# Attention scores issued for two steps at once, in a hybrid attention and retention layer on eight cores

## The chip, the cores and the metric

The kernel runs on all 8 cores of one Trainium2 chip. Each core works on its own share of the tokens and exchanges nothing with the others. The metric is the device time of the slowest core, in microseconds. The engines are named as in the profile: PE is TensorE (PEld its weight loads), ACT is ScalarE, DVE is VectorE, POOL is GpSimd, SP is SyncE.

## The reference, cut to what matters

One layer with two branches on the same modulated, normalised input `h`: differential attention and retention. Both are projected, gated, added, projected again and normalised. The change touches the attention alone:

```python
def _diff_attention(q, k, v, lam):
    ...
        s = jnp.einsum('bqhmd,bkhmd->bmhqk', qblk.astype(F32), kf) * scale
        p = jax.nn.softmax(s, axis=-1)
        w = p[:, 0] - lam * p[:, 1]
        return jnp.einsum('bhqk,bkhd->bqhd', w, vf)
```

There are 8 heads. Each has two maps `m` of 64 query and key dimensions, and values of 128 dimensions. A core has 512 context tokens (two requests of 256, which see only themselves), and 1024 latent queries that see 256 cached and 2048 latent keys.

## The kernel before

The program is written out engine by engine, with semaphores between them, in five stages: set-up, normalisation and transposes (`pe_ln`), attention (`pe_attn`), retention (`pe_ret`) and the output (`pe_out`). Inside a stage each engine runs its instructions in the order in which the Python loop writes them; a program-wide meeting of all engines stands between stages. The change is in the attention stage, in `pe_attn`, which writes PE's order.

**Steps.** A head is cut into 6 groups of 256 queries, and a group into steps of 256 keys: `GROUP_STEPS = (1, 1, 9, 9, 9, 9)`, so 38 steps a head and 304 in all. `gs` numbers them through the whole stage. I number a head's steps 0 to 37; since 38 is even, a head's step has the parity of its `gs`. The last steps of the groups are 0, 1, 10, 19, 28 and 37. For a step `gs`

- `scores` (matmuls at L740) makes four matmuls of 64 rows by 128 columns over 256 queries: two blocks of keys, two maps. They fill one of two pairs of PSUM banks, by `gs % 2`, and wait until the exponential of step `gs - 2` has read that pair (`s.ex`);
- ACT turns the pair into `E[gs % 3]` in one instruction of 1024 columns (L813, a wait on `s.sc` ahead of it);
- `products` (L759) waits for that exponential, then makes eight matmuls of 129 columns with `E` as weights. They add into PSUM banks 4 and 5 through a group. Column 129 of the values is 1, which gives the sums of the softmax.

After the last step of a group DVE reads banks 4 and 5 (`fin`, L913 to L924), and the first `products` of the next group waits for its last read (`s.o_rd`).

**Filling.** `plan_attention` spreads the projections of head `h + 1` over the steps of head `h`: 16 units, each cut into 8 parts of some 512 columns (L723, or L720 for values). A step gets 3 parts (2 in steps 8 and 18), a last step 6 (5 in steps 28 and 37). Head 7 has none left to fill with. A unit is read out of its bank by DVE, with ACT (`gate`, a tanh at L802) for the three units `z` and POOL for the rotations. `turn` (L769, two transposes of 128 columns) transposes a finished group 3 steps or so later, in one of the same two banks 6 and 7.

**Order around the change.** Ahead of the loop stand `scores` of steps 0 and 1. Behind `products` of a step `gs` stands `scores` of step `gs + 2`, and behind that the parts and the transposes that the plan put at `gs`. ACT runs exponential by exponential, with the tanh of a `z` unit that was finished at step `gs - 1` behind the exponential of `gs`.

Of the kernel before, what the change touches and what calls it, by code (L numbers as in the profile page):

```python
# [340 lines left out]
def meet(eng, s, ph, me):  # L341

    eng.sem_inc(s.end[ph, me], 1)  # L343
    for other in ENGS:
        if other != me:
            eng.wait_ge(s.end[ph, other], 1)
# [331 lines left out]
def p2_steps():  # L678
    gs = 0
    for h in range(8):  # L680
        for g in range(6):
            for kp in range(GROUP_STEPS[g]):
                yield h, g, kp, gs
                gs += 1


def keys2(t, h, g, kp, j):

    i = h % 2
    if g < 2:  # L690
        c = g * 2 + j
        return t.kT[i][:, c * 128:(c + 1) * 128], t.vS[i][:, c, 0:129]
    if kp == 0:
        return t.ckT[:, h, j * 128:(j + 1) * 128], t.cvb[:, j, h, 0:129]
    c = 4 + (kp - 1) * 2 + j
    return t.kT[i][:, c * 128:(c + 1) * 128], t.vS[i][:, c, 0:129]
# [5 lines left out]
def pe_attn(nc, d, t, s):  # L702
    pe = nc.tensor
    PS = t.PS

    def part(h, kind, a, x):
        i = h % 2
        b = PLAN2.bank[h, kind, a]
        W = t.WA[i]
        c0 = WCOL[kind]  # L710
        if x == 0:
            if PLAN2.free[h, kind, a]:
                pe.wait_ge(s.u_dve, PLAN2.free[h, kind, a])
            if (kind, a) == HEAD_UNITS[0]:
                pe.wait_ge((s.wa_ld0, s.wa_ld1)[i], 16 * (h // 2 + 1))
        if kind == "v":
            t4 = x // 2
            tt = a * 4 + t4
            for kt in range(x % 2 * 4, x % 2 * 4 + 4):
                ins = pe.matmul(PS[:, b, t4 * 128:(t4 + 1) * 128], lhsT=t.hT[:, kt, tt * 128:(tt + 1) * 128],  # L720
                                rhs=W[:, kt, c0:c0 + 128], start=(kt == 0), stop=(kt == 7))
        else:
            ins = pe.matmul(PS[:, b, :], lhsT=W[:, x, c0:c0 + 128], rhs=t.hT[:, x, a * 512:(a + 1) * 512],  # L723
                            start=(x == 0), stop=(x == 7))
        if x == PARTS - 1:
            ins.then_inc(s.u_pe, 1)

    def scores(h, g, kp, gs):
        i = h % 2
        q0 = g * 256  # L730
        if g == 0:
            pe.wait_ge(s.u_dve, max(U2[h, "k", 0], U2[h, "q", 0]) + 1)
        if g == 2 and kp == 0:
            pe.wait_ge(s.rope_add, 6 * (h + 1))
        if gs >= 2:
            pe.wait_ge(s.ex, gs - 1)
        for j in range(2):
            kap, _ = keys2(t, h, g, kp, j)
            for m in range(2):
                ins = pe.matmul(PS[:, (gs % 2) * 2 + m, j * 256:(j + 1) * 256], lhsT=kap[64 * m:64 * m + 64, :],  # L740
                                rhs=t.qT[i][64 * m:64 * m + 64, q0:q0 + 256], start=True, stop=True)
        ins.then_inc(s.sc, 1)

    def products(h, g, kp, gs):
        gi = h * 6 + g
        if g == 0:
            pe.wait_ge(s.u_dve, U2[h, "v", 0] + 1)
        if g == 2 and kp == 1:
            pe.wait_ge(s.u_dve, U2[h, "v", 4] + 1)
        if kp == 0 and gi:  # L750
            pe.wait_ge(s.o_rd, 5 * gi)
        pe.wait_ge(s.ex, gs + 1)
        E = t.E[gs % 3]
        last = kp == GROUP_STEPS[g] - 1
        for j in range(2):
            _, vap = keys2(t, h, g, kp, j)
            for qt in range(2):
                for m in range(2):
                    ins = pe.matmul(PS[:, 4 + qt, m * 256:m * 256 + 129],  # L759
                                    lhsT=E[:, m, j, qt * 128:(qt + 1) * 128], rhs=vap,  # L760
                                    start=(kp == 0 and j == 0 and m == 0), stop=(last and j == 1), skip_group_check=True)
        ins.then_inc(s.av, 1)

    def turn(gi):
        b = PLAN2.bank["tr", gi]
        pe.wait_ge(s.u_dve, PLAN2.free["tr", gi])
        pe.wait_ge(s.on, 2 * gi + 2)
        for qt in range(2):
            ins = pe.matmul(PS[:, b, qt * 128:(qt + 1) * 128], lhsT=t.on[gi % 3][:, qt, :], rhs=t.identb,  # L769
                            start=True, stop=True)  # L770
        ins.then_inc(s.u_pe, 1)

    for h, kind, a in PLAN2.first:
        for x in range(PARTS):
            part(h, kind, a, x)
    steps = list(p2_steps())
    scores(*steps[0])
    scores(*steps[1])
    for h, g, kp, gs in steps:
        products(h, g, kp, gs)  # L780
        if gs + 2 < len(steps):
            scores(*steps[gs + 2])
        for ev in PLAN2.post[gs]:
            if ev[0] == "u":
                part(*ev[1:])
            elif ev[0] == "tr":
                turn(ev[1])
    pe.drain()
    meet(pe, s, 2, "pe")
# [726 lines left out]
def build_program():  # L1516
    nc = bass.Bass("TRN2", target_bir_lowering=False)
    d = declare_io(nc)
    t = alloc_tiles(nc)
    s = alloc_sems(nc)  # L1520
    for stage in (pe_setup, pe_ln, pe_attn, pe_ret, pe_out):
        stage(nc, d, t, s)
    for stage in (act_setup, act_ln, act_attn, act_ret, act_out):
        stage(nc, d, t, s)
    for stage in (dve_setup, dve_ln, dve_attn, dve_ret, dve_out):
        stage(nc, d, t, s)
    for stage in (pool_setup, pool_ln, pool_attn, pool_ret, pool_out):
        stage(nc, d, t, s)
    for stage in (sp_setup, sp_ln, sp_attn, sp_ret, sp_out):
        stage(nc, d, t, s)  # L1530
    return nc
# [139 lines left out]
```

## Time and profile before

| | us |
|---|---|
| median of 3 runs (1359.26 to 1360.1) | 1359.94 |
| profiled execution, its own time | 1357.5 |
| its span on the slowest core (core 6) | 1356.3 |
| spans of the eight cores | 1344.8 to 1356.3 |
| PE busy | 1047.6 (77%) |
| DVE busy | 587.1 (43%) |
| ACT busy | 573.6 (42%) |
| POOL busy | 324.9 (24%) |

The attention loop's first `products` starts at 252.0 us of the span and its last at 778.8. The profile page gives sums over the whole span, which mixes five stages; the stage is read from the timeline, where each row has a start, a length, the engine, the source line, and in brackets how long the engine had idled before it and what ended that. A row of several matmuls is as long as from the start of the first to the modelled end of the last, and ends overlap the next row's start; so the time that a block takes on PE is read from start to start.

### The profile page before, as it was taken

To read this page: it belongs to the slowest core of one execution; us is meant where nothing else is said; L and a number is where in the kernel's file an instruction comes from. 1 tells how busy PE (TensorE), PEld (TensorE's weight loads), DVE (VectorE), ACT (ScalarE), POOL (GpSimd) and SP (SyncE) were. 2 spreads that over 40 slices of the span, in tenths; PEclk is the share of its full clock that TensorE was granted. 3 is DMA by queue.
4 is the path that set the end of the run, shared out by engine and by line. 5 is a ranking of instruction groups with operands and counts; after the bars stand their busy time and mean duration, and the time that the engine had idled before them with its cause. 6 is when DMAs were issued, how large, how long until landed. Compare 5 with 4: busy or idle time off the path is not lost.

```text
span 1356.3 us, 26138 instructions; the slowest of 8 cores (1344.8 to 1356.3 us)
## 1 busy us (share of the span) xinstructions
PE 1047.6 (77%) x9136; PEld 650.7 (48%) x9224; DVE 587.1 (43%) x1591; ACT 573.6 (42%) x840; POOL 324.9 (24%) x446
## 2 busy tenths in 40 slices
PE   1344346599999999999998789988998289999950
PEld 0033224265656565656565466666666234444420
DVE  0045524445454545454544224444444312112697
ACT  0034421565656565656566734544555212222112
POOL 4300013223232323232321011222211312221233
PEclk9555569799999999999998989999999589999985
DMA  8923341102020202020003001111110273421253
GB/s 150 141 67 115 126 115 31 19 17 33 18 32 17 33 18 32 17 32 18 2 17 48 1 10 27 28 26 26 29 26 5 54 117 51 62 33 30 94 155 124
DMA packets 47270, 67.73 MB, mean 50 GB/s; under 512 B 3876, under 2 KB 37414, under 8 KB 46758
## 3 DMA queue, kind: packets, MB, share of 16 engines
q0 software_dynamic: 33024, 31.46, 16.3%
q1 hardware_dynamic: 14120, 34.61, 7.7%
q8 instruction: 77, 1.26, 0.4%
q14 instruction: 49, 0.40, 0.1%
HBM read 85.98 MB, written 11.53 MB: 72 GB/s over the span
## 4 chain that ended last, share of the span: by engine, by line
PE 59%; DVE 15%; issue 9%; ACT 6%; DMA 6%; POOL 3%; SPq 1%; DVEq 1%; ACTq 0%; POOLq 0%
PE PS L1367 12%; PE PS L759 10%; PE PS L723 9%; PE PS L1120 7%; PE PS L740 6%; PE PS L720 4%; PE PS L1125 3%; DVE s_Z L1445 2%; DMA s_XT<-xs 2%; ACT s_E L813 2%; DMA s_wm<-w_mod 1%; ACT s_XN L536 1%; DVE s_oa L920 1%; DVE s_st6b L1448 1%; DMA s_WG<-wg 1%
## 5 line engine op out<-in xcount | busy, mean ns | idle before, releaser
L813 ACT ACTIVATE s_E<-PS 128x1024 bf16<-128x1024 f32 x304 | 308.3, 1024 | 182.9 <-PE PS L740 182.7
L759 PE MATMUL PS<-s_vS,s_E 128*128 128x129 bf16 x2176 | 171.1, 222 | 34.9 <-ACT s_E L813 28.5
L723 PE MATMUL PS<-s_hT,s_WA 128*128 128x512 bf16 x644 | 178.3, 386 | 19.6 <-POOLq L343 11.5
L759 PEld LDWEIGHTS PS<-s_vS,s_E 128*128 128x128 bf16 x2176 | 142.5, 99 | 84.8 <-issue 51.1
L1120 PE MATMUL PS<-s_WR,s_hT 128*128 128x256 bf16 (+1 forms) x1280 | 141.6, 266 | 8.0 <-ACT s_qpl L1209 6.8
L1120 PEld LDWEIGHTS PS<-s_WR,s_hT 128*128 128x128 bf16 x1280 | 115.0, 99 | 22.8 <-issue 9.1
L740 PE MATMUL PS<-s_qT,s_kT 64*128 64x256 bf16 x1088 | 107.5, 277 | 0.0
L1367 PE MATMUL PS<-s_hT,s_WG 128*128 128x512 bf16 x376 | 87.9, 384 | 16.6 <-DMA s_WG<-wg 16.2
L723 PEld LDWEIGHTS PS<-s_hT,s_WA 128*128 128x128 bf16 x704 | 55.0, 98 | 88.1 <-issue 55.2
L1000 POOL TENSOR_TENSOR s_ss<-s_ss,s_eps 128x2 f32<-128x2 f32 x48 | 9.6, 200 | 343.5 <-DVE s_o L924 343.4
L720 PE MATMUL PS<-s_WA,s_hT 128*128 128x128 bf16 x1280 | 87.6, 220 | 1.1 <-DVE s_tza L898 1.1
L566 PE MATMUL PS<-s_ident,s_XN 128*128 128x128 f32 x160 | 38.5, 423 | 58.1 <-ACT s_XN L536 58.1
L720 PEld LDWEIGHTS PS<-s_WA,s_hT 128*128 128x128 bf16 x1280 | 72.7, 98 | 18.8 <-issue 17.8
L972 POOL TENSOR_TENSOR s_rs<-s_rs,s_ropeS 128x512 f32<-128x512 f32 x48 | 61.0, 1271 | 43.5 <-DVE s_rs L906 43.2
L1424 DVE SCALAR_TENSOR_TENSOR s_ta<-s_ta,PS 128x512 f32<-128x512 f32 x24 | 16.5, 688 | 125.9 <-PE PS L1367 125.9
L1392 ACT ACTIVATE s_ta<-PS,s_bgTh 128x512 f32<-128x512 f32 x24 | 16.5, 688 | 123.5 <-PE PS L1367 123.5
L1367 PEld LDWEIGHTS PS<-s_hT,s_WG 128*128 128x128 bf16 x384 | 37.9, 99 | 62.6 <-issue 18.6
L1489 POOL TENSOR_TENSOR s_mT<-s_ta,s_tr 128x512 bf16<-128x512 f32 x24 | 30.3, 1262 | 142.6 <-DVE s_tr L1428 142.6
L566 PEld LDWEIGHTS PS<-s_ident,s_XN 128*128 128x128 f32 x160 | 31.5, 222 | 66.2 <-issue 66.2
L405 PE MATMUL PS<-s_wm,s_silT 128*2 128x512 bf16 x48 | 18.6, 558 | 49.3 <-DVE s_silT L425 25.5
L1258 DVE TENSOR_TENSOR s_kd<-PS,s_kdcol 128x256 bf16<-128x256 f32 x48 | 20.3, 423 | 81.3 <-PE PS L1120 81.3
L1379 PE MATMUL PS<-s_WO,s_mT 128*128 128x512 bf16 x188 | 46.2, 407 | 10.4 <-DVE s_Z L1441 7.5
(175 smaller groups left out, 1603.8 us busy)
## 6 DMA issues: line engine op xcount, KB each, us to landing
s_XT<-xs SPq DMA_DIRECT2D x32, 512.0 KB, 4.3
s_WA<-wa POOLq DMA_DIRECT2D x8, 1024.0 KB, 10.4
s_WG<-wg POOLq DMA_DIRECT2D x8, 1024.0 KB, 9.0
s_wm<-w_mod POOLq DMA_DIRECT2D x48, 128.0 KB, 7.4
s_WR<-wr POOLq DMA_DIRECT2D x8, 768.0 KB, 7.7
y<-s_Y SPq DMA_DIRECT2D x12, 512.0 KB, 5.3
nk<-s_stage_k SPq DMA_DIRECT2D x8, 256.0 KB, 2.0
nv<-s_stage_v SPq DMA_DIRECT2D x8, 256.0 KB, 2.0
```

What stands on the lines that cost most here:

```text
L566: ins = pe.transpose(t.PS[:, kt, tt * 128:(tt + 1) * 128], t.XN[g % 3][:, kt * 128:(kt + 1) * 128], t.ident)
L720: ins = pe.matmul(PS[:, b, t4 * 128:(t4 + 1) * 128], lhsT=t.hT[:, kt, tt * 128:(tt + 1) * 128], rhs=W[:, kt, c0:c0 + 128], start=(kt == 0) ...
L723: ins = pe.matmul(PS[:, b, :], lhsT=W[:, x, c0:c0 + 128], rhs=t.hT[:, x, a * 512:(a + 1) * 512], start=(x == 0), stop=(x == 7))
L740: ins = pe.matmul(PS[:, (gs % 2) * 2 + m, j * 256:(j + 1) * 256], lhsT=kap[64 * m:64 * m + 64, :], rhs=t.qT[i][64 * m:64 * m + 64, q0:q0 + ...
L759: ins = pe.matmul(PS[:, 4 + qt, m * 256:m * 256 + 129], lhsT=E[:, m, j, qt * 128:(qt + 1) * 128], rhs=vap, start=(kp == 0 and j == 0 and m ...
L813: act.activation(out=t.E[gs % 3], in_=PS[:, b:b + 2, :].rearrange("p m (j q) -> p m j q", j=2), func=AF.Exp, scale=0.125).then_inc(s.ex, 1)
L972: pool.tensor_tensor(out=t.rs[ri % 2], in0=t.rs[ri % 2], in1=t.ropeS[:, (a - 1) * 512:a * 512], op=ALU.mult).then_inc(s.rope_m, 1)
L1120: ins = pe.matmul(PS[:, b, t2 * 256:t2 * 256 + 256 - c0], lhsT=t.hT[:, kt, tt * 128:(tt + 1) * 128], rhs=t.WR[i][:, kt, c0:256], start=(kt ...
L1125: ins = pe.matmul(PS[:, b, :], lhsT=t.WR[i][:, kt, 256:384], rhs=t.hT[:, kt, a * 512:(a + 1) * 512], start=(kt == 0), stop=(kt == 7))
L1367: ins = pe.matmul(PS[:, b, :], lhsT=W[:, kt, q * 128:(q + 1) * 128], rhs=src[:, kt, tok], start=(kt == 0), stop=(kt == 7))
L1379: ins = pe.matmul(PS[:, n % 8, :], lhsT=t.mT[:, kt, tt * 128:(tt + 1) * 128], rhs=t.WO[:, kt, hf * 512:(hf + 1) * 512], start=(kt == 0), s ...
L1489: pool.tensor_tensor(out=t.mT[:, j, tg * 512:(tg + 1) * 512], in0=t.ta[n % 2], in1=t.tr[n % 2], op=ALU.add).then_inc(s.g_m, 1)
```

## The change

`scores` is no longer issued behind every step's `products`. Behind the `products` of an odd step `gs` stand now both `scores(gs + 1)` and `scores(gs + 2)`; behind those of an even step stand none. Nothing else is edited: semaphores, buffers, the plan of parts and the orders of the other engines are the same.

```diff
@@ -778,8 +778,10 @@
     scores(*steps[1])
     for h, g, kp, gs in steps:
         products(h, g, kp, gs)
-        if gs + 2 < len(steps):
-            scores(*steps[gs + 2])
+        if gs % 2 == 1:
+            for nxt in (gs + 1, gs + 2):
+                if nxt < len(steps):
+                    scores(*steps[nxt])
         for ev in PLAN2.post[gs]:
             if ev[0] == "u":
                 part(*ev[1:])
```

Where it moves instructions, on PE. First steps 11 to 13 of head 0, before; L759 is `products`, L740 `scores`, L723 parts of the next head's projections, and the three numbers behind `s_E` stand for the three buffers of exponentials:

```order
L759 MATMUL PS<-s_cvb_91,s_E_80_122 128x129 x8
L740 MATMUL PS<-s_qT_72_114,s_kT_74_116 128x256 x4
L723 MATMUL PS<-s_hT_43,s_WA_50_92 128x512 x3
L759 MATMUL PS<-s_vS_76_118,s_E_78_120 128x129 x8
L740 MATMUL PS<-s_qT_72_114,s_kT_74_116 128x256 x4
L723 MATMUL PS<-s_hT_43,s_WA_50_92 128x512 x3
L759 MATMUL PS<-s_vS_76_118,s_E_79_121 128x129 x8
```

The same three steps in the changed kernel:

```order
L759 MATMUL PS<-s_cvb_91,s_E_80_122 128x129 x8
L740 MATMUL PS<-s_qT_72_114,s_kT_74_116 128x256 x8
L723 MATMUL PS<-s_hT_43,s_WA_50_92 128x512 x3
L759 MATMUL PS<-s_vS_76_118,s_E_78_120 128x129 x8
L723 MATMUL PS<-s_hT_43,s_WA_50_92 128x512 x3
L759 MATMUL PS<-s_vS_76_118,s_E_79_121 128x129 x8
```

The scores of step 12, which stood one step earlier (behind the products of step 10), now stand with those of step 13 behind the products of step 11, directly in the step before the one that uses them.

Second, PE at the end of a group, steps 9 to 11 of head 0, before:

```order
L759 MATMUL PS<-s_vS_76_118,s_E_78_120 128x129 x8
L740 MATMUL PS<-s_qT_72_114,s_ckT_90 128x256 x4
L723 MATMUL PS<-s_hT_43,s_WA_50_92 128x512 x3
L759 MATMUL PS<-s_vS_76_118,s_E_79_121 128x129 x8
L740 MATMUL PS<-s_qT_72_114,s_kT_74_116 128x256 x4
L723 MATMUL PS<-s_hT_43,s_WA_50_92 128x512 x6
L759 MATMUL PS<-s_cvb_91,s_E_80_122 128x129 x8
```

The same place in the changed kernel:

```order
L759 MATMUL PS<-s_vS_76_118,s_E_78_120 128x129 x8
L740 MATMUL PS<-s_qT_72_114,s_kT_74_116 128x256 x4
L740 MATMUL PS<-s_qT_72_114,s_ckT_90 128x256 x4
L723 MATMUL PS<-s_hT_43,s_WA_50_92 128x512 x3
L759 MATMUL PS<-s_vS_76_118,s_E_79_121 128x129 x8
L723 MATMUL PS<-s_hT_43,s_WA_50_92 128x512 x6
L759 MATMUL PS<-s_cvb_91,s_E_80_122 128x129 x8
```

Between the products of step 10, the last of its group, and those of step 11, which wait for DVE, six parts are left where there were a step's scores and six parts.

Third, PE in head 7, where there are no parts, steps 6 to 8, before:

```order
L759 MATMUL PS<-s_vS_77_119,s_E_80_122 128x129 x8
L740 MATMUL PS<-s_qT_73_115,s_kT_75_117 128x256 x4
L759 MATMUL PS<-s_vS_77_119,s_E_78_120 128x129 x8
L740 MATMUL PS<-s_qT_73_115,s_kT_75_117 128x256 x4
L759 MATMUL PS<-s_vS_77_119,s_E_79_121 128x129 x8
```

and in the changed kernel:

```order
L759 MATMUL PS<-s_vS_77_119,s_E_80_122 128x129 x8
L759 MATMUL PS<-s_vS_77_119,s_E_78_120 128x129 x8
L740 MATMUL PS<-s_qT_73_115,s_kT_75_117 128x256 x8
L759 MATMUL PS<-s_vS_77_119,s_E_79_121 128x129 x8
```

Two steps' products follow each other with nothing between them, and two steps' scores stand behind the second.

## Rows read from the trace of the kernel before

**Rows 1.** Page, part 1: busy time, share of span, instructions, by engine.

```profile
PE 1047.6 (77%) x9136; PEld 650.7 (48%) x9224; DVE 587.1 (43%) x1591; ACT 573.6 (42%) x840; POOL 324.9 (24%) x446
```

**Rows 2.** Windows of heads 0 to 6, then head 7: stretch, length, busy, clock, DMA.

```profile
262.00:728.00 466.00, 433.83 (x4904) 272.69 (x4957) 233.00 (x689) 277.38 (x284) 145.28 (x168) 1.00 0.10 21
728.00:779.00 51.00, 37.88 (x445) 24.20 (x446) 15.23 (x63) 36.28 (x37) 6.64 (x13) 0.90 0.24 32
```

**Rows 3.** Timeline of PE and ACT, step 12 of head 3, step 13's start.

```profile
480.10 0.62 PE L759 MATMUL PS<-s_vS,s_E 128*128 128x129 bf16 x8
480.65 0.39 PE L740 MATMUL PS<-s_qT,s_kT 64*128 64x256 bf16 x4
480.98 0.82 PE L723 MATMUL PS<-s_hT,s_WA 128*128 128x512 bf16 x3
481.63 0.62 PE L759 MATMUL PS<-s_vS,s_E 128*128 128x129 bf16 x8
...
481.20 1.02 ACT L813 ACTIVATE s_E<-PS 128x1024 bf16<-128x1024 f32 x1 [0.51 <-PE PS L740]
```

**Rows 4.** Waits of PE in heads 0 to 6 (262 to 728): total, times, longest.

```profile
PE PS L759 <- DVE s_oa L920: 11.9, 21, 0.9
PE PS L769 <- DVE s_r L907: 8.8, 7, 1.5
PE PS L759 <- ACT s_E L813: 2.4, 8, 0.6
```

**Rows 5.** Timeline in head 7: two exponentials, the second alone, products.

```profile
738.75 1.94 ACT L813 ACTIVATE s_E<-PS 128x1024 bf16<-128x1024 f32 x2 [0.49 <-PE PS L740]
...
739.67 1.02 ACT L813 ACTIVATE s_E<-PS 128x1024 bf16<-128x1024 f32 x1
...
739.92 0.62 PE L759 MATMUL PS<-s_vS,s_E 128*128 128x129 bf16 x8 [0.44 <-ACT s_E L813]
```

**Rows 6.** Timeline of PE ahead of the loop: 128-column matmuls, two steps' scores.

```profile
221.26 5.52 PE L720 MATMUL PS<-s_WA,s_hT 128*128 128x128 bf16 x96 [1.12 <-DVE s_tza L898]
...
230.17 0.61 PE L740 MATMUL PS<-s_qT,s_kT 64*128 64x256 bf16 x8
```

**Rows 7.** Timeline of PE, head 3: products of steps 10, 11, 19 and 20.

```profile
476.06 0.62 PE L759 MATMUL PS<-s_vS,s_E 128*128 128x129 bf16 x8
...
478.57 0.61 PE L759 MATMUL PS<-s_cvb,s_E 128*128 128x129 bf16 x8 [0.17 <-issue]
...
490.90 0.62 PE L759 MATMUL PS<-s_vS,s_E 128*128 128x129 bf16 x8
...
494.23 0.61 PE L759 MATMUL PS<-s_cvb,s_E 128*128 128x129 bf16 x8 [0.94 <-DVE s_oa L920]
```

**Rows 8.** Timeline of PE, head 3: the transposes of step 2.

```profile
464.39 0.27 PE L769 MATMUL PS<-s_identb,s_on 128*128 128x128 bf16 x2 [1.26 <-DVE s_r L907]
```

**Rows 9.** Timeline of ACT, step 35 of head 6: tanh of a gate, next exponentials.

```profile
722.72 0.60 ACT L802 ACTIVATE s_tmpz<-PS 128x512 f32<-128x512 f32 x1 [1.26 <-PE PS L723]
...
723.21 1.93 ACT L813 ACTIVATE s_E<-PS 128x1024 bf16<-128x1024 f32 x2
```

**Rows 10.** Timeline of PE, head 7: products of steps 1, 11, 29 and 37.

```profile
729.53 0.62 PE L759 MATMUL PS<-s_vS,s_E 128*128 128x129 bf16 x8 [1.57 <-DVE s_oa L920]
...
745.61 0.61 PE L759 MATMUL PS<-s_cvb,s_E 128*128 128x129 bf16 x8 [1.57 <-DVE s_oa L920]
...
768.74 0.88 PE L759 MATMUL PS<-s_cvb,s_E 128*128 128x129 bf16 x8 [1.57 <-DVE s_oa L920]
...
778.75 0.61 PE L759 MATMUL PS<-s_vS,s_E 128*128 128x129 bf16 x8 [0.60 <-ACT s_E L813]
```

**Rows 11.** Windows in head 7, columns as in rows 2: around falls of the clock.

```profile
728.00:731.40 3.40, 0.94 (x12) 0.58 (x12) 3.25 (x13) 1.91 (x3) 2.88 (x5) 1.00 0.06 2
731.40:738.20 6.80, 6.16 (x50) 4.17 (x51) 3.45 (x15) 3.27 (x4) 1.09 (x3) 0.50 1.12 133
765.50:768.90 3.40, 1.50 (x21) 0.88 (x20) 1.83 (x9) 2.61 (x3) 0.00 (x0) 1.00 0.00 0
```

## The prediction

> **What bounds the kernel now.** I read the page's busy times first: PE is busy 77% of the span, no other engine above 43% [rows 1]. That is an average over five stages, so I took windows of the stage that the change touches. Through heads 0 to 6 PE is busy 433.8 of 466 us at the full granted clock of 1.00 (2.4 GHz), ACT 277.4 [rows 2]: PE is the bound there, and what its timeline needs from start to start is the price. In head 7, which has no parts to fill with, PE is busy 37.9 of 51 us and ACT 36.3: neither is full, so a chain between the two decides.
>
> The timeline of one plain step in head 3 [rows 3] reads, start to start: products 0.55 us, scores 0.33, three parts 0.65, together 1.53. The exponential that these scores feed starts 0.55 after the scores start (480.65 to 481.20) and takes 1.02. It is not needed at 481.63 but a step later, at 483.17. So before the change an exponential has a whole step of slack, and the waits of PE confirm it: in seven heads `products` waited for ACT 8 times, 2.4 us in all, against 11.9 us for DVE's reads at group ends and 8.8 us for the transposes' bank [rows 4].
>
> **What the change does to a plain pair.** Call the odd step o. Before, a pair of steps is 2 x 1.53 = 3.07. Now PE runs products(o), scores(o+1), scores(o+2), parts, products(o+1), parts, products(o+2).
>
> What it removes: one switch into the 64-row matmuls and one out of them, in each pair. Matmuls of 128 columns follow each other at 5.52 / 96 = 0.057 us or a little less [rows 6], so eight products should take 0.45, and the scores start 0.55 behind their start: 0.10 for the way in. Eight scores' matmuls in one block last 0.61 where four last 0.39 [rows 6, 3], so a second step's scores cost 0.22 in the same block, against 0.33 when they stand alone: 0.11 for the way out. Saved: 0.21 a pair, if PE is what decides. The Trainium skill has a rule that names this mechanism (TensorEngine Tiling, Tiling Modes, Key Properties): changing the tiling mode drains the TensorE. The trace agrees, at some 0.1 us a change; a sum by that rule alone would be the first rival below.
>
> What it adds: scores(o+1) used to be issued behind products(o-1) and now stands behind products(o), right ahead of the step that needs it. From the start of products(o): the scores start at 0.55, the exponential at 0.55 + 0.55 = 1.10, and ends at 2.12. The hand-over from there to the products is read in head 7: the exponential of 738.75 ends at 739.77, and the products that waited start at 739.92, 0.15 later [rows 5]. So products(o+1) cannot start before 2.27. PE has by then the products 0.55, two scores' blocks 0.33 + 0.22, and three parts 0.65: 1.75. A wait of **0.52** is new, and behind it in PE's queue stand the parts of o+1, products(o+2) and the next two scores; DVE and POOL wait for those parts and have slack (43% and 24% busy). Then products(o+1) take 0.45 (no switch behind them) and its parts 0.65, so products(o+2) would start at 2.27 + 1.10 = 3.37. Its exponential can start 0.92 behind the one before it [rows 5], at 2.02, ends at 3.04, and lets products start at 3.19: covered. The pair takes **3.37 against 3.07, +0.30**: the wait of 0.52 less the 0.21 saved.
>
> **The 19 pairs of a head, 0 to 6**, named by their odd step:
> - Ten plain pairs (3, 5, 11, 13, 15, 21, 25, 29, 31, 33), some with a `turn` of 0.11 in both kernels: +0.30 each, +3.0.
> - Pairs 7 and 17, with 2 parts in the even step: before 3.07 - 0.22 = 2.85. Now the even step has 0.45 + 0.43 = 0.88, less than the 0.92 between two exponentials, so 2.27 + 0.92 = 3.19. At most +0.34 each; a `turn` hides in the wait of pair 7, so I take +0.6 for both.
> - Pairs 23 and 35: the odd step finishes a `z` unit, and its tanh comes between the two exponentials, which moves the second by 0.49 [rows 9], to products at 3.68. +0.6 for pair 23; in pair 35 the kernel before already waits for it once (the 8 waits of [rows 4]), so +0.2.
> - Pairs 9 and 27, whose even step is the last of its group. Products of the next step wait for DVE's reads: 478.57 - 476.06 = 2.51 from products to products [rows 7], whatever PE does in between. Before: 1.53 + 2.51 = 4.04. Now 2.27 + 2.51 = 4.78. The moved scores used to lie in that wait. About +0.7 each, +1.4.
> - Pair 19, odd step last: 494.23 - 490.90 = 3.33, DVE again (it copies the `k` unit first) [rows 7]. Both scores hide in it, and the even step is 1.10 and not 1.53: **-0.45**.
> - Pair 1: the transposes of step 2 wait 1.26 for DVE [rows 8], so its scores cost nothing before either: 0. Pair 37: both steps end groups, 2.51 each in both kernels: 0.
>
> Sum: 3.0 + 0.6 + 0.8 + 1.4 - 0.45 = 5.35 a head, **+37.5 us** for seven.
>
> **Head 7.** Without parts a plain pair is now 3.19 (the two exponentials in a row behind one pair of scores). Before, exponential, products and scores of each parity form a loop of 1.02 + 0.15 + 0.55 + 0.55 = 2.27 for two steps. From products of step 1: step 2 at 2.51 (DVE), step 3 at 3.19, step 9 at 12.76, step 10 at 15.03, step 11 at 17.54, step 19 at 30.30, step 21 at 33.49, step 27 at 43.06, step 28 at 45.33, step 29 at 47.84, step 37 at 60.60. Before, the same way took 778.75 - 729.53 = 49.22 [rows 10]. **+11.4 us**.
>
> **The clock.** After a stretch with PE busy 0.94 of 3.4 us, and again after 1.50 of 3.4, the granted clock fell to 0.50 (1.2 GHz) for some microseconds, in which PE was busy 6.16 of 6.80 [rows 11]. In the changed head 7 a plain pair has PE busy about 1.8 of 3.19 us, and around steps 0, 10 and 28 much less, so I expect some four falls of one or two pairs each where there were two. A row of eight products lasts 0.88 in such a fall and not 0.62 [rows 10], to 1.0 over all of it; with slower scores ahead of the exponential a pair loses some 0.65. My walk is at full clock, the row of before holds its two falls: 4 x 1 to 2 x 0.65 = 2.6 to 5.2, I take **+4**. In heads 0 to 6 PE stays busy over 80% in plain pairs, and I add nothing.
>
> Retention and output stages are not touched and start later as a whole. Nothing of the weight loads moves: they are released once a head, and land long before use.
>
> Sum: 37.5 + 11.4 + 4 = 52.9, say +53. The profiled execution took 1357.5, the median shown is 2.4 above it; on the median that is 1360 + 53 = **1413 us**.
>
> **Rivals.**
> - *The exponentials stay covered, and only the switches count (faster).* Then a pair saves 0.21: 133 pairs in heads 0 to 6 give -28; head 7 would still lose 11. 1360 - 28 + 11 = 1343. It decides if PE has 1.72 us of work (0.55 + 1.02 + 0.15) between the start of the scores and products(o+1). With three parts it has 0.55 + 0.65 = 1.20, and it would take six. For it: the drains are in the rows. Against it: only 6 of 38 steps have five or six parts, and those wait for DVE. Chance 0.03.
> - *The other waits absorb more.* The 20.7 us for DVE in heads 0 to 6 [rows 4] shrink when PE comes later. I counted them as fixed from products to products; if all of them shrank away as well, +53 would be +33, 1393. Chance 0.12. Against it: they hang on DVE work that starts when PE is done, so they move along.
> - *The clock falls in heads 0 to 6 too.* Around the transposes of step 2 the scores move out and PE idles near 1.8 us, and 0.5 follow in the next pair. Once a head for 6.8 us at half the clock, as at 731.4, PE loses 3.4: +24, 1437. Against it: the clock stayed at 1.00 there with idle times of 1.26 to 1.5. Chance 0.12.
> - *No change.* If issue order did not matter because PE's queue ran ahead. The order of PE is fixed and the scores of o+1 stand behind products(o). Chance 0.01.
>
> **Numbers.** My forecast (+40 to +65) has 0.72. The range runs from the case of absorbed waits to that of the clock, 1393 to 1437; outside lie the faster rival and half of what is beyond each end. A measurement of this kernel can tell about 0.2% from no change. Faster by over that 0.03, within 0.01, slower 0.96.
>
> **What would show it.** In the changed profile: waits of L759 for ACT's L813 in heads 0 to 6 of about 0.5 us some 100 times (50 to 60 us in all, where they were 2.4); in a plain pair products at 0, 2.27 and 3.37; eight scores in one row of 0.61; 4.78 over pair 9; 3.19 in head 7, whose 49.2 become 61 to 66; the stages behind as long as now. Wrong would be: products(o+1) at 1.75 (covered), an exponential that starts only behind both scores (2.49), or a clock under 1.00 between 262 and the end of head 6.

## The result

| | before | changed |
|---|---|---|
| median of 3 runs | 1359.94 us (1359.26 to 1360.1) | 1414.31 us (1413.77 to 1415.16) |
| profiled execution, its own time | 1357.5 | 1414.31 |
| slowest core's span | 1356.3 (core 6) | 1413.3 (core 7) |

The ratio is 1.040 (95% interval 1.038 to 1.043): slower by 54 us, where 53 were forecast. In the second series of experiments the changed kernel took 1413.7 against 1359.4 us, ratio 1.038 (1.033 to 1.043). A few executions of these kernels ran 3 to 7% longer, with a lower granted clock on the four cores of one die; the ratios leave them out, and the medians, which keep them, move by under 1 us for it.

**Where the time is.** From the timeline of each core I took the starts of `products` (every eighth matmul of L759) and cut the span at those of head 0's step 0, of head 7's steps 0 and 1, and of the last step. Medians of eight cores:

| | before | changed | difference |
|---|---|---|---|
| heads 0 to 6 (266 steps) | 475.0 us | 509.8 us | +34.8 |
| head 7, step 1 to step 37 | 49.1 | 68.6 | +19.5 |
| last products to the end of the span | 574.7 | 577.3 | +2.6 |

The last line is within what cores differ by (573.4 to 577.5 before), and in the kernels below it lies between 574.5 and 577.0; I put nothing down to it. The rest is in the two lines that the prediction named. The three lines add up to 56.9, as the two profiled spans differ (57.0) and not as the medians do (54.4): the profiled execution of before was 2.4 under its median.

### The profile page after: what moved, and what is told of

It reads as the page before. It is cut to its first block, busy times and chain, and to the rows that moved or that the text cites. A ratio compares the mean times of both kernels' runs of the same rounds, so it can differ in the third digit from the quotient of the medians.

```text
span 1413.3 us, 26226 instructions; the slowest of 8 cores (1401.9 to 1413.3 us)
## 1 busy us (share of the span) xinstructions
PE 1057.9 (75%) x9224; PEld 664.4 (47%) x9224; DVE 586.6 (42%) x1591; ACT 560.9 (40%) x840; POOL 324.4 (23%) x446
## 4 chain that ended last, share of the span: by engine, by line
PE 51%; DVE 14%; ACT 14%; issue 11%; DMA 6%; POOL 3%; SPq 1%; DVEq 1%; ACTq 0%; POOLq 0%
PE PS L1369 12%; PE PS L759 11%; ACT s_E L815 10%; PE PS L1122 7%; PE PS L723 5%; PE PS L740 4%; PE PS L1127 3%; PE PS L720 2%; DVE s_Z L1447 2%; DMA s_XT<-xs 2%; DMA s_wm<-w_mod 1%; DVE s_oa L922 1%; ACT s_XN L536 1%; DVE s_st6b L1450 1%; DVE s_st L487 1%
## 5 line engine op out<-in xcount | busy, mean ns | idle before, releaser
L815 ACT ACTIVATE s_E<-PS 128x1024 bf16<-128x1024 f32 x304 | 296.9, 1021 | 273.1 <-PE PS L740 273.1
L759 PE MATMUL PS<-s_vS,s_E 128*128 128x129 bf16 x2176 | 176.6, 227 | 84.6 <-ACT s_E L815 77.1
L759 PEld LDWEIGHTS PS<-s_vS,s_E 128*128 128x128 bf16 x2176 | 140.4, 101 | 161.0 <-issue 147.5
L723 PE MATMUL PS<-s_hT,s_WA 128*128 128x512 bf16 x704 | 192.7, 386 | 14.3 <-POOLq L343 12.2
L1369 PE MATMUL PS<-s_hT,s_WG 128*128 128x512 bf16 x384 | 88.6, 385 | 15.2 <-DMA s_WG<-wg 15.2
L723 PEld LDWEIGHTS PS<-s_hT,s_WA 128*128 128x128 bf16 x704 | 58.4, 99 | 72.7 <-issue 40.4
L740 PE MATMUL PS<-s_qT,s_kT 64*128 64x256 bf16 x1088 | 90.7, 284 | 0.0
L720 PEld LDWEIGHTS PS<-s_WA,s_hT 128*128 128x128 bf16 x1280 | 74.1, 98 | 11.5 <-issue 10.4
L405 PE MATMUL PS<-s_wm,s_silT 128*2 128x512 bf16 x48 | 20.5, 603 | 49.5 <-DVE s_silT L425 28.1
L1127 PE MATMUL PS<-s_hT,s_WR 128*128 128x512 bf16 x192 | 45.0, 378 | 12.6 <-ACT s_onr L1226 12.1
```

The lines of the kernel that those rows point to most:

```text
L759: ins = pe.matmul(PS[:, 4 + qt, m * 256:m * 256 + 129], lhsT=E[:, m, j, qt * 128:(qt + 1) * 128], rhs=vap, start=(kp == 0 and j == 0 and m ...
L815: act.activation(out=t.E[gs % 3], in_=PS[:, b:b + 2, :].rearrange("p m (j q) -> p m j q", j=2), func=AF.Exp, scale=0.125).then_inc(s.ex, 1)
L1127: ins = pe.matmul(PS[:, b, :], lhsT=t.WR[i][:, kt, 256:384], rhs=t.hT[:, kt, a * 512:(a + 1) * 512], start=(kt == 0), stop=(kt == 7))
L1369: ins = pe.matmul(PS[:, b, :], lhsT=W[:, kt, q * 128:(q + 1) * 128], rhs=src[:, kt, tok], start=(kt == 0), stop=(kt == 7))
```

## The profile after

The page of the changed kernel, part 1 (busy time, share of the span, instructions), and two lines of part 5 (the group, then busy, mean ns, and idle time before it with its releasers):

```profile
PE 1057.9 (75%) x9224; PEld 664.4 (47%) x9224; DVE 586.6 (42%) x1591; ACT 560.9 (40%) x840; POOL 324.4 (23%) x446
...
L815 ACT ACTIVATE s_E<-PS 128x1024 bf16<-128x1024 f32 x304 | 296.9, 1021 | 273.1 <-PE PS L740 273.1
L759 PE MATMUL PS<-s_vS,s_E 128*128 128x129 bf16 x2176 | 176.6, 227 | 84.6 <-ACT s_E L815 77.1
```

The exponential is now L815 (two lines longer a file). No engine does more work than in [rows 1]: the busy times are within some 2% (the trace of before lacks 88 of PE's 9224 matmul records). What grew is idle time: ACT idled 273 us for scores, PE now 77 us for exponentials.

Waits of PE from 262 us to the end of head 6 (total, times, longest), which answer to [rows 4]:

```profile
PE PS L759 <- ACT s_E L815: 39.2, 117, 0.6
PE PS L759 <- DVE s_oa L922: 19.0, 28, 0.9
PE PS L769 <- DVE s_r L909: 10.2, 7, 1.7
```

The wait for ACT went from 8 times and 2.4 us to 117 times and 39.2 us: some 16 or 17 in each of seven heads, that is in the pairs whose odd step does not end a group. DVE's line grew from 11.9 to 19.0: the scores that used to lie in the waits at even group ends.

Timeline of PE over plain pairs, and of ACT for the two exponentials of the first pair (the second row of ACT is the second exponential alone), which answer to [rows 3]:

```profile
504.90 0.62 PE L759 MATMUL PS<-s_vS,s_E 128*128 128x129 bf16 x8
505.45 0.61 PE L740 MATMUL PS<-s_qT,s_kT 64*128 64x256 bf16 x8
505.99 0.82 PE L723 MATMUL PS<-s_hT,s_WA 128*128 128x512 bf16 x3
507.17 0.62 PE L759 MATMUL PS<-s_vS,s_E 128*128 128x129 bf16 x8 [0.35 <-ACT s_E L815]
507.62 0.81 PE L723 MATMUL PS<-s_hT,s_WA 128*128 128x512 bf16 x3
508.27 0.62 PE L759 MATMUL PS<-s_vS,s_E 128*128 128x129 bf16 x8
...
506.00 1.94 ACT L815 ACTIVATE s_E<-PS 128x1024 bf16<-128x1024 f32 x2 [1.63 <-PE PS L740]
...
506.92 1.02 ACT L815 ACTIVATE s_E<-PS 128x1024 bf16<-128x1024 f32 x1
```

Read it as the sum did. Scores start 0.55 behind the products, the first exponential 0.55 later, 1.02 long, and the products 0.15 behind its end: 507.17 - 504.90 = 2.27. The even step is 508.27 - 507.17 = 1.10. The pair takes 3.37. Eight scores take 0.54 to the next row's start, where twice four took 0.66, and the products without scores behind them 0.45. The new idle time shows as 0.35 in brackets: it is counted from the modelled end of the last part, 0.17 behind the point at which the next matmul could have started. The 0.52 of the sum is the same wait, from start to start.

Head 7, timeline of PE at the full clock, then at half of it:

```profile
778.25 0.62 PE L759 MATMUL PS<-s_vS,s_E 128*128 128x129 bf16 x8 [1.11 <-ACT s_E L815]
779.16 0.61 PE L759 MATMUL PS<-s_vS,s_E 128*128 128x129 bf16 x8 [0.30 <-ACT s_E L815]
779.71 0.61 PE L740 MATMUL PS<-s_qT,s_kT 64*128 64x256 bf16 x8
781.43 0.62 PE L759 MATMUL PS<-s_vS,s_E 128*128 128x129 bf16 x8 [1.11 <-ACT s_E L815]
...
789.38 1.94 PE L759 MATMUL PS<-s_vS,s_E 128*128 128x129 bf16 x16 [1.11 <-ACT s_E L815]
791.25 1.04 PE L740 MATMUL PS<-s_qT,s_kT 64*128 64x256 bf16 x8
792.22 0.39 PE L769 MATMUL PS<-s_identb,s_on 128*128 128x128 bf16 x2
793.18 1.94 PE L759 MATMUL PS<-s_vS,s_E 128*128 128x129 bf16 x16 [0.57 <-ACT s_E L815]
```

A pair is 781.43 - 778.25 = 3.18 at full clock and 793.18 - 789.38 = 3.80 at half. Windows of the same core: heads 0 to 6, head 7 from the products of step 1 to those of step 37, and three stretches of it (stretch, length, busy PE, PEld, DVE, ACT, POOL, granted clock, DMA), which answer to [rows 2, 11]:

```profile
262.00:755.00 493.00, 423.10 (x4879) 273.48 (x4880) 231.42 (x684) 260.47 (x278) 146.69 (x169) 1.00 0.10 20
767.90:836.60 68.70, 47.25 (x444) 32.65 (x444) 13.79 (x57) 34.88 (x36) 5.34 (x11) 0.65 0.16 24
768.00:775.00 7.00, 5.29 (x44) 3.52 (x43) 4.68 (x20) 3.04 (x4) 2.68 (x5) 0.52 1.14 164
775.00:788.00 13.00, 6.94 (x98) 5.10 (x98) 2.33 (x10) 6.65 (x7) 0.43 (x2) 1.00 0.23 35
788.00:815.00 27.00, 20.79 (x178) 14.41 (x172) 3.78 (x15) 13.57 (x14) 1.34 (x3) 0.51 0.01 1
```

Heads 0 to 6 keep the clock at 1.00, as before. Head 7 has 0.65 in the mean, 0.90 before: after a stretch with PE busy 6.94 of 13 us it fell and stayed at 0.50 for 27 us. Three of eight cores had it at 0.50 for 37 to 41 us on end, over more than half of the head. The same stretch of head 7 on the cores with the least and the most time at half the clock, core 2 and core 3:

```profile
764.40:831.00 66.60, 43.20 (x445) 29.95 (x446) 13.73 (x57) 34.89 (x36) 5.35 (x11) 0.75 0.18 25
...
761.00:830.80 69.80, 48.41 (x444) 33.64 (x445) 13.74 (x57) 34.88 (x36) 5.34 (x11) 0.61 0.16 24
```

## The experiments

The theory: the changed order has only 1.20 us of PE work between the start of a step's scores and its products, and the exponential needs 1.72. The rivals to it: the blocks themselves cost PE time; the loss is that of cover at group ends; the hand-over to head 7, or its clock, is the cause of what is lost there. Each series ran beside the kernel before (1357.9 us median with e1, e2, e3 and e4, 1359.4 with the others). Heads 0 to 6 and head 7 are given as in the table above, and each edit is against the changed kernel unless the text says otherwise.

### e1_pair_first

```diff
+        if gs % 2 == 1:
+            for nxt in (gs + 1, gs + 2):
+                if nxt < len(steps):
+                    scores(*steps[nxt])
         products(h, g, kp, gs)
-        if gs % 2 == 1:
-            for nxt in (gs + 1, gs + 2):
-                if nxt < len(steps):
-                    scores(*steps[nxt])
```

> Both steps' scores are kept in one block, but the block stands ahead of products(o) and not behind them; everything else is the changed kernel. Theory (the change costs because the exponential of o+1 has only 1.20 us of PE work to hide behind, where it needs 0.55 + 1.02 + 0.15 = 1.72): from the scores' start PE now has the block 0.55 with its ways in and out, products 0.45 and three parts 0.65 ahead of products(o+1), about 1.75, so the new wait goes and the saved switches count: a plain pair 2.85 instead of 3.37 (3.07 before), group ends 0.3 to 0.4 shorter than before since both scores lie in DVE's wait; head 7 pairs 2.64 (2.27 before), limited by the two exponentials in a row. In all 1335 to 1348. Rival 1 (eight scores in one block, or products without scores behind them, cost time on PE itself): stays above 1395. Rival 2 (what was lost are the scores as cover at group ends alone): about 1404.

Measured: 1345.5 us, ratio 0.991 (0.989 to 0.992), **0.9% faster than the kernel before**. Heads 0 to 6: 461.2; head 7: 47.8. Its timeline of PE in head 3, from the scores of steps 14 and 15 to the products of step 14, and ACT:

```profile
477.48 0.61 PE L740 MATMUL PS<-s_qT,s_kT 64*128 64x256 bf16 x8
478.02 0.63 PE L759 MATMUL PS<-s_vS,s_E 128*128 128x129 bf16 x8
478.49 0.81 PE L723 MATMUL PS<-s_hT,s_WA 128*128 128x512 bf16 x3
479.20 0.62 PE L759 MATMUL PS<-s_vS,s_E 128*128 128x129 bf16 x8
...
478.03 1.94 ACT L815 ACTIVATE s_E<-PS 128x1024 bf16<-128x1024 f32 x2 [1.03 <-PE PS L740]
```

From scores to products(o+1) are 479.20 - 477.48 = 1.72, exactly the chain of the exponential; parts that should take 0.65 take 0.71, so 0.06 is still exposed. A plain pair without transposes (5 or 15) is 2.91 from products to products, against 3.37 and, before, 3.07. The same block of eight, with 0.45 us of products moved to its other side, turns a loss of 35 us in heads 0 to 6 into a gain of 14. The block does not cost time on PE, and if only the cover at group ends had come back, some 10 us in pairs 9 and 27, the time would have stayed at 1404.

### e2_pair_heads_0_6

```diff
-        if gs % 2 == 1:
-            for nxt in (gs + 1, gs + 2):
-                if nxt < len(steps):
-                    scores(*steps[nxt])
+        if h < 7 and gs % 2 == 1:
+            scores(*steps[gs + 1])
+            scores(*steps[gs + 2])
+        elif h == 7 and gs + 2 < len(steps):
+            scores(*steps[gs + 2])
```

> The change in heads 0 to 6 alone; head 7 issues its scores step by step, as the kernel before. Splits the 54 us. From the trace of the changed kernel: heads 0 to 6 +35, head 7 +19 to 20. Expected 1360 + 35 = 1395 (1393 to 1398), head 7 back at 49 us from products of step 1 to those of step 37. If head 7's loss comes from something that heads 0 to 6 hand over (late DVE, a clock already low), it stays above 1405.

Measured: 1393.0 us, ratio 1.026 (1.024 to 1.028), +35.1. Heads 0 to 6: 509.8; head 7: 49.0. The two losses add up and are independent: head 7 takes nothing over from the heads ahead of it.

### e3_half_exp and its control, e3b_before_half_exp

```diff
-        act.activation(out=t.E[gs % 3], in_=PS[:, b:b + 2, :].rearrange("p m (j q) -> p m j q", j=2),
+        n_j = 2 if gs < 3 else 1
+        act.activation(out=t.E[gs % 3][:, :, 0:n_j, :],
+                       in_=PS[:, b:b + 2, 0:n_j * 256].rearrange("p m (j q) -> p m j q", j=n_j),
```

The same edit in the changed kernel and in the kernel before.

> The changed kernel, with each exponential from step 3 on cut to the first 256 of its 512 key-query columns per map (512 columns in the instruction, not 1024); the other half of E keeps old values. Leaves out half the softmax's exponentials; PE's work is the same. Theory: the chain from the scores' start to the products is 0.55 + 0.6 + 0.15 = 1.30 against 1.20 us of cover, so products(o+1) start at 1.85 and not 2.27, a plain pair 2.95, gate pairs near that too: 16 pairs x 0.42 x 7 = -47, gate pairs another -4, head 7 -15 to -25. In all 1335 to 1350. Rival (time of PE's own order): only the 20 us of head 7 go, 1392 or more.

> The control of e3_half_exp: the kernel before with the same cut of the exponentials (leaves out the same half of them from step 3 on). Theory (exponentials are covered in its heads 0 to 6): they stay at 472 to 475 us, head 7 falls from 49 to 42 to 45; in all 1348 to 1354, so that with short exponentials the changed order is no slower than the old one in heads 0 to 6 (465 against 472 or more). Rival (the exponentials bound the kernel before too): heads 0 to 6 under 466, and the changed order stays behind by tens of us.

Measured: the changed order 1351.9 us, ratio 0.996 (0.994 to 0.997); the old order 1348.0, ratio 0.990 (0.985 to 0.994). Heads 0 to 6: 465.2 against 471.4; head 7: 52.5 against 41.8. The page of the first, part 5 (301 of the 304 exponentials are halved), and its timeline of PE at a plain pair:

```profile
L816 ACT ACTIVATE s_E<-PS 128x512 bf16<-128x512 f32 (+1 forms) x304 | 168.5, 599 | 335.4 <-PE PS L740 335.4
...
475.86 0.61 PE L759 MATMUL PS<-s_cvb,s_E 128*128 128x129 bf16 x8 [0.61 <-DVE s_oa L924]
476.40 0.61 PE L740 MATMUL PS<-s_qT,s_kT 64*128 64x256 bf16 x8
476.95 0.82 PE L723 MATMUL PS<-s_hT,s_WA 128*128 128x512 bf16 x3
477.69 0.61 PE L759 MATMUL PS<-s_vS,s_E 128*128 128x129 bf16 x8
478.79 0.62 PE L759 MATMUL PS<-s_vS,s_E 128*128 128x129 bf16 x8
```

An exponential of 0.60 lets products(o+1) start 1.83 behind products(o), and the pair takes 2.93. Taking 0.42 us from ACT took 45 us from heads 0 to 6 of the changed order (509.8 to 465.2) and 4 from the old one (475.0 to 471.4). With next to no exponential to wait for (products(o+1) come 0.74 behind the parts that should take 0.65), the changed order is the faster one there, by 6 us. 1351.9 is 2 us above the expected range: head 7 went to 52.5, 16 us less, at the low side of the 15 to 25 I gave, and its clock still fell.

### e4_filler_head_7

```diff
+        if h == 7 and (gs - 266) % 9 in (6, 7, 8, 0, 1, 2, 3) and 6 <= gs - 266 < 37:
+            pe.wait_ge(s.u_dve, U2["tr", 43 + (gs - 266 - 4) // 9] + 1)
+            for _ in range(3):
+                pe.matmul(PS[:, 7, 256:512], lhsT=t.identb, rhs=t.hT[:, 0, 0:256], start=True, stop=True)
```

It stands behind the scores of the changed kernel.

> The changed kernel with three extra matmuls of 256 columns behind the scores or products of 25 steps of head 7 (6 to 12, 15 to 21, 24 to 30, 33 to 36), into a part of PSUM bank 7 that nobody reads. They add work (0.32 us a step at full clock) into PE's waits. Theory: the pair of head 7 took up to 3.80 and not 3.19 because the granted clock was 0.50 for most of the head; with PE busier it stays at 1.00 more of the time, and head 7 goes from 68.7 to 61 to 65 us: 1407 to 1411. If the clock is not the cause, the time stays at 1414 or rises by the added work.

Measured: 1407.4 us; head 7 63.8 (62.3 to 65.3), where the changed kernel has 68.6. Its timeline of PE, and windows of head 7 of the same core number, with the fillers and, last, in the changed kernel:

```profile
792.50 0.61 PE L759 MATMUL PS<-s_vS,s_E 128*128 128x129 bf16 x8 [0.89 <-ACT s_E L819]
...
795.68 0.62 PE L759 MATMUL PS<-s_vS,s_E 128*128 128x129 bf16 x8 [0.67 <-ACT s_E L819]
796.13 0.49 PE L788 MATMUL PS<-s_hT,s_identb 128*128 128x256 bf16 x3
...
767.00:829.00 62.00, 44.45 (x500) 30.17 (x496) 12.98 (x55) 33.95 (x36) 4.88 (x11) 0.89 0.20 27
```

```profile
767.00:829.00 62.00, 42.40 (x405) 29.37 (x403) 10.37 (x42) 31.01 (x32) 3.04 (x7) 0.67 0.19 23
```

75 useless matmuls made head 7 shorter by 4.8 us in the median, and shorter on every core: 62.3 to 65.3 us where the changed kernel has 66.6 to 69.8. The whole kernel was 49.5 us above the kernel before of its series, where the changed one is 54.4 and 54.3 above. The granted clock over the same 62 us is 0.89 and not 0.67; the pair stays at 795.68 - 792.50 = 3.18 with the fillers in its waits. So at least 4.8 of the 19.5 us in head 7 are the clock's. The walk of the prediction, at full clock, ends at 60.6: 11.5 us for the exponentials. The 3.2 from there to 63.8 hold the falls that are left, most of them around its first steps, which have no fillers (7 to 21 us at half the clock, by core), and delays that the walk left out.

### e5_single_first

```diff
-        products(h, g, kp, gs)
         if gs + 2 < len(steps):
             scores(*steps[gs + 2])
+        products(h, g, kp, gs)
```

An edit of the kernel before.

> The kernel before, with each step's scores issued ahead of that step's products and not behind them: earlier, but never two steps in one block. It tells what the block itself is worth against what the earlier place is worth. Theory (a block of two saves ways into and out of the 64-row matmuls, 0.15 to 0.21 us a pair, as long as the exponentials are covered): heads 0 to 6 as before, 474 to 476 us, since the exponentials had slack there already and the switches are as many as before; head 7, whose loop of exponential, products and scores loses the products, 43 to 46 us instead of 49. In all 1352 to 1356 where the kernel before takes 1358. Rival (the earlier place made the 12 us of the pair ahead of the products): heads 0 to 6 at 461 to 463, in all 1342 or less.

Measured: 1353.3 us, ratio 0.995 (0.992 to 0.997). Head 7: 41.5, better than the 43 to 46 expected. Heads 0 to 6: 472.7 to 474.8 on four cores, 479.0 to 479.7 on the others, which I had not expected. On those the clock fell around step 2 of four heads, for 3.4 us each time; on two of the first four it fell once, on the other two never. Windows of core 3, columns as above, and behind them the same place in the kernel before, core 6, head 3:

```profile
321.70:325.20 3.50, 1.95 (x17) 0.86 (x16) 3.41 (x14) 1.02 (x1) 1.86 (x4) 1.00 1.00 159
325.20:328.60 3.40, 3.26 (x18) 1.60 (x19) 2.41 (x5) 0.94 (x1) 1.99 (x2) 0.53 0.90 136
```

```profile
461.40:464.80 3.40, 1.92 (x18) 1.00 (x18) 3.40 (x13) 1.43 (x2) 2.12 (x3) 1.00 0.95 122
464.80:468.20 3.40, 3.39 (x32) 1.70 (x32) 3.04 (x8) 1.45 (x2) 2.00 (x3) 1.00 1.12 189
```

The transposes of step 2 wait for DVE, and the scores that stood in that wait are now done ahead of it; PE is busy 1.95 of 3.5 us, and the clock is near half (0.53) in the stretch behind. In the kernel before the place looks much alike (1.92 of 3.4 us), and the clock stays at 1.00: the trace does not tell the two apart. The place of the scores alone is worth nothing in a plain pair (3.07, as before) and 7.6 us in head 7. Over seven heads it wins 3 us in pair 19 and loses 5 in pairs 1 and 3, where these falls are: in the mean of the cores heads 0 to 6 end 2 us above before. The block of two is what takes a plain pair from 3.07 to 2.91.

### e6_hybrid

```diff
-        products(h, g, kp, gs)
-        if gs % 2 == 1:
-            for nxt in (gs + 1, gs + 2):
-                if nxt < len(steps):
-                    scores(*steps[nxt])
+        if h < 7 and gs % 2 == 1:
+            scores(*steps[gs + 1])
+            scores(*steps[gs + 2])
+        elif h == 7 and gs + 2 < len(steps):
+            scores(*steps[gs + 2])
+        products(h, g, kp, gs)
```

> Both: the block of two ahead of the products in heads 0 to 6, single scores ahead of the products in head 7, where there are no parts. Heads 0 to 6 461 to 463 as in e1_pair_first, head 7 43 to 46 instead of 47.8: 1340 to 1344. If the hand-over between the two orders costs something, or the clock falls more often in head 7, 1345 or more.

Measured: 1339.0 us, ratio 0.983 (0.978 to 0.989): **20 us faster than the kernel before and 75 faster than the change** beside it. Heads 0 to 6: 461.0; head 7: 40.4. Its waits of PE from 262 us to the end of head 6:

```profile
PE PS L759 <- DVE s_oa L923: 15.7, 27, 0.8
PE PS L769 <- DVE s_r L910: 15.2, 19, 1.8
PE PS L740 <- ACT s_E L816: 2.5, 7, 0.6
PE PS L759 <- ACT s_E L816: 0.2, 1, 0.2
```

ACT is out of PE's way again. What is left is DVE: its reads at group ends and the transposes' bank, which PE now reaches earlier (8.8 us before, 15.2 now). The 133 pairs times 0.15 us would be 20, and 14 arrive. The starts of the products show where the rest is: pairs 1, 3 and 13, whose transposes wait for DVE, take 7.9 us more over seven heads than before, and all other steps 21.6 less. Some 1 to 2 of the 7.9 us are the clock's, which fell once or twice for 3.4 us in heads 0 to 6 (behind their first steps) on every core here and in e1. Core 0, around step 2 of head 3:

```profile
456.80:460.20 3.40, 1.51 (x14) 0.91 (x17) 3.40 (x13) 0.00 (x0) 2.38 (x4) 1.00 1.21 198
460.20:463.60 3.40, 3.40 (x24) 2.09 (x23) 2.29 (x6) 1.94 (x2) 1.13 (x2) 0.50 0.47 77
```

The changed kernel ran once more beside these, as the yardstick.

> The changed kernel once more, beside the others on this chip, as the yardstick for e4_filler_head_7 and e2_pair_heads_0_6: 54 to 55 us above the kernel before; heads 0 to 6 509 to 510 us, head 7 66 to 70.

Measured: 1413.7 us; heads 0 to 6 509.3, head 7 68.5.

## Why the prediction held, and where it didn't

- **The bound and the mechanism.** Right. The exponential's chain of 1.72 us had 1.20 us of cover; 2.27, 1.10 and 3.37 stand in the trace to the hundredth. e1 (cover 1.66, wait 0.06) and e3 (chain 1.30) move each side of that inequality by itself, and the time follows both.
- **The 19 pairs, +37.5.** Measured +34.8. In head 3 of the changed kernel the steps 15 to 22 read, start to start, 2.27, 1.10, 2.27, 0.91, 3.29, 1.11, 2.27, 1.21, as summed. Per head that is 5.0 and not 5.35: pair 1 gained 0.13 in the mean where I had 0, and pairs 3 and 13, whose transposes wait for their bank, lost 0.22 and not 0.30 each. The first two steps of head 0, which the sum left out, gained 0.1 a head, and the others are within 0.1.
- **Head 7, +11.4 and the clock, +4.** Measured +19.5 together; **the clock was the mis-sized term**. I had four falls of one or two pairs. The price per pair was right (3.80 - 3.18 = 0.62, I had 0.65), the number was not: with a mean clock of 0.65 the slowest core spent some 48 of 68.7 us at half of it, 12 or 13 pairs. The plain pair of the changed head 7 has PE busy 1.8 of 3.19 us; I let the clock fall only behind the thinner places around steps 0, 10 and 28, though no row had shown what a whole head of such pairs does to it. The cores measure the term: core 2 has some 34 us at half the clock and takes 66.6, core 3 some 54 and 69.8, so 0.15 us for each of them, as 0.62 in 3.80. From these two I estimate some 61 us at full clock. The walk's 60.6 held, and the clock took 7 to 8 us of the 68.6, twice what I gave it; e4 gives 4.8 of them back.
- **The two misses cancel**, -2.7 and +4.1; that the total comes to 53 against 54 is partly luck. Two smaller things cancel as well: the profiled execution of before was 2.4 us under its median, and the stages behind took 2.6 us longer, which the sum had at nothing.
- **What would show it.** I gave waits of about 0.5 us, 50 to 60 us in all; the view shows 0.35 and 39.2. The wait is as long as summed, but the view counts it from a modelled end that lies 0.17 us late. The number of times (some 100) held, at 117.
- **The drain.** I read 0.21 us a pair from the rows. In e1 a pair is 1.17 + 1.74 = 2.91 from products to products, 0.16 under 3.07, with 0.06 of exposed wait; in e3 it is 2.93 with a wait of 0.09. Both give some 0.22. The Trainium skill (TensorEngine Tiling (Array Packing), Tiling Modes, Key Properties) says that a change of the tiling mode drains the TensorE. The trace agrees in so far as one way in and out fewer saves 0.22 us; what PE does in that time no run here shows.
- **The rivals.** Faster, because only switches count: the mechanism is real, and its condition (1.72 us of cover) was not met. e1 nearly meets it and takes 1345 where I had priced the rival at 1343, but that is luck: heads 0 to 6 gained 14 us and not 28, and head 7 gained 1.3 where the price had it lose 11. Absorbed waits: the DVE line grew and did not shrink. Clock in heads 0 to 6: it stayed at 1.00 in the changed kernel, and fell in e1, e5 and e6, at the very place that I had named. A fall there cost 1.0 to 1.5 us, read from pairs 1 and 3 with and without one, and not the 3.4 of my price.

## What to carry to other kernels

When work is moved later, count from its start to its consumer: the latency of the whole chain (here 0.55 + 1.02 + 0.15 us) against the work that still lies between. Work can be grouped to save switches, but the group belongs as early as its buffers allow: the same two-step block gains 12 us ahead of the products and costs 54 behind them. And where there is nothing to fill with, as in the last head, use the order with the shortest loop.

## What the runs showed of the hardware that I had not expected

- The half clock held on in a pattern of short waits: no idle time of PE in the changed head 7, up to its last products, was over 1.9 us, and yet the clock was at 0.50 for 27 to 41 us on end on four cores. The kernel before, with idle times of up to 1.57 us in the same head, had it at 0.50 for 3.4 to 6.8 us at a time.
- In e5 the clock fell in heads 0 to 6 four times on four cores, once on two and never on two, with the same instructions, which moved those heads by 5 to 7 us. A sum for such a place should keep both outcomes.
- Useless matmuls in PE's waits shortened head 7: 75 of 256 columns, 4.8 us, by a clock of 0.89 in place of 0.67.
